# Wide halves of the first two weight units ahead of the last two token tiles, and residual reloads one by one

**Profiler page.** One profiled execution on the slowest core, in us unless ns is written; L12 is line 12 of the kernel. 1 busy time (PEld: TensorE's weight loads), 2 busy tenths in 40 slices (PEclk: granted clock), 3 DMA queues, 4 the chain that ended last, 5 costly groups with the idle time before them and its releaser, 6 DMA issues. The chain is left out here.

```text
span 4428.6 us, 46673 instructions
## 1 busy us (share of the span) xinstructions
PE 3826.3 (86%) x16385; PEld 2563.4 (58%) x16385; DVE 3139.1 (71%) x5972; ACT 954.6 (22%) x2688; POOL 1621.9 (37%) x1125
## 2 busy tenths in 40 slices
PE   6986679889789999999999996899878889988987
PEld 4875657568665444454444543676766555555554
DVE  5878778469989987797777762153899967666663
ACT  2324423111321111111111112231131111111111
POOL 4325457100015555465555542200003444444441
PEclk7997889999999999999999997989999989999998
DMA  3110046546459999999999991203549999999995
GB/s 130 58 48 1 1 156 200 183 137 231 169 213 413 413 415 409 420 416 414 415 419 417 415 387 54 90 1 110 164 191 344 417 416 417 418 417 414 419 416 209
DMA packets 350599, 1214.98 MB, mean 274 GB/s; under 512 B 24928, under 2 KB 164384, under 8 KB 263328
## 3 DMA queue, kind: packets, MB, share of 16 engines
q0 software_dynamic: 92160, 671.13, 36.3%
q1 hardware_dynamic: 254464, 527.25, 32.7%
q10 hardware_dynamic: 3744, 13.63, 0.8%
HBM read 1160.43 MB, written 51.48 MB: 274 GB/s over the span
## 5 line engine op out<-in xcount | busy, mean ns | idle before, releaser
L2188 PE MATMUL peer_bank<-h,peer_work 128*128 128x512 f32 x2560 | 1203.3, 619 | 190.0 <-POOL peer_work L1660 190.0
L1649 POOL DMA_INDIRECT ring<-in_uv,peer_idx x508 | 731.5, 1440 | 1387.3 <-DVE peer_idx L1956 967.5
L2188 PEld LDWEIGHTS peer_bank<-h,peer_work 128*128 128x128 f32 x2560 | 505.7, 199 | 770.3 <-issue 546.3
L2028 DVE CUSTOM_DVE_ANT_0 ring<-ring,peer_fb 128x1024 f32<-128x1024 f32 x508 | 656.0, 1291 | 45.1 <-DMA ring<-in_uv,peer_idx 43.6
L2179 PE MATMUL peer_bank<-peer_fTD,h 128*128 128x384 f32 (+1 forms) x2048 | 572.2, 433 | 2.5 <-ACT peer_work L1710 1.4
L2179 PE MATMUL peer_bank<-peer_fTD,peer_work 128*128 128x384 f32 (+1 forms) x2048 | 572.2, 432 | 0.0
L2000 DVE SCALAR_TENSOR_TENSOR peer_acc<-ring,peer_wts,peer_acc 128x1024 f32<-128x1024 f32 x313 | 425.5, 1359 | 200.3 <-ACT peer_wts L1722 199.9
L1660 POOL TENSOR_TENSOR peer_work<-ring,peer_work 128x384 f32<-128x384 f32 (+1 forms) x256 | 254.4, 994 | 744.6 <-ACT ring L1754 403.3
L2179 PEld LDWEIGHTS peer_bank<-peer_fTD,h 128*128 128x128 f32 x2048 | 388.9, 190 | 204.8 <-issue 58.8
L2179 PEld LDWEIGHTS peer_bank<-peer_fTD,peer_work 128*128 128x128 f32 x2048 | 389.1, 190 | 203.6 <-issue 61.7
L1754 ACT ACTIVATE ring<-peer_bank 128x384 f32<-128x384 f32 (+1 forms) x256 | 111.9, 437 | 1409.9 <-PE peer_bank L2179 1409.8
(11 more groups left out here) (287 smaller groups left out, 4981.4 us busy)
## 6 DMA issues: line engine op xcount, KB each, us to landing
h<-in_vb SPq DMA_DIRECT2D x256, 512.0 KB, 9.0
peer_work<-in_wqm SPq DMA_DIRECT2D x144, 512.0 KB, 4.3
h<-in_uT SPq DMA_DIRECT2D x128, 512.0 KB, 9.3
peer_work<-in_uT SPq DMA_DIRECT2D x128, 512.0 KB, 8.4
att_ada<-in_ada_w SPq DMA_DIRECT2D x40, 1024.0 KB, 5.1
gd<-ring SPq DMA_DIRECT2D x40, 1024.0 KB, 3.8
peer_work<-gd SPq DMA_DIRECT2D x16, 1536.0 KB, 32.6
peer_work<-gd SPq DMA_DIRECT2D x16, 1024.0 KB, 26.4
```

What stands on the lines that cost most here:

```text
L1649: nc.gpsimd.indirect_dma_start(ring[plan.slot[p]], None, core.dram[f"uv{layer}"], bass.IndirectOffsetOnAxis(ap=idx[:, g % 2, k:k + 1], axi ...
L2028: nc.vector.tensor_tensor_reduce(u, u, fb[g % 2][:], 1.0, 0.0, ALU.mult, ALU.add, dots[:, g % 2, k:k + 1]).then_inc(S["dot"], 1)
L2188: last = nc.tensor.matmul(bank[:, 2 * d + half, :], W[:, j % 3, d * P:(d + 1) * P], v_slot[j % 4][:, half * 512:half * 512 + 512], start=( ...
```

**Timings so far.**

| | before |
|---|---|
| median of 3 runs | 4435.41 us (4429.09 to 4437.91) |
| the profiled execution | 4430.48 us |
| its span, and mean granted TensorE clock | 4428.6 us, 0.939 |
| busy PE / DVE / POOL / ACT | 3826.3 / 3139.1 / 1621.9 / 954.6 us |
| projection 0, 62 to 88 us: busy PE / DVE / ACT / POOL, granted clock | 14.02 / 8.23 / 17.34 / 16.93 us, 0.58 |
| projection 1, 2724 to 2762 us: busy PE / DVE / ACT / POOL, granted clock | 12.73 / 20.81 / 26.73 / 13.23 us, 0.50 |
| projection 1, 2762 to 2850 us: the same | 80.05 / 7.11 / 9.58 / 30.15 us, 0.96 |
| end of expert phase 1 and final norm, 4380 to 4428 us: the same | 22.72 / 10.99 / 7.00 / 2.18 us, 0.79 |

**Task.**

```python
a = _rmsnorm(h, norm_mix_g[layer]) * (1.0 + sc1) + sh1
ac = _rmsnorm(hc, norm_mix_g[layer]) * (1.0 + csc1) + csh1
if layer % 2 == 0:
    y, yc = _mixer_ab(a, ac, ab_w_in[i], ...)      # begins with a @ w_in and ac @ w_in
else:
    y, yc = _mixer_ga(a, ac, ga_w_in[i], ...)      # the same
h = h + gt1 * y
f = _rmsnorm(h, norm_ffn_g[layer]) * (1.0 + sc2) + sh2
...
h = h + gt2 * _peer(f, ...)                        # layer 0: the context tokens too
return _rmsnorm(h, final_norm_g)
```

**Modification.** In a projection TensorE turns four tiles, then does the wide half (512 latent tokens) of unit 0, turns tile 4, does the wide half of unit 1, turns tile 5, waits for all low parts, and does the narrow halves (256 context tokens) of units 0 and 1. GpSimd makes the low parts in the order tiles 0 to 3, unit 0, tile 4, unit 1, tile 5. In projection 1 VectorE casts units 0 and 1 after tiles 0 and 1. At the end of an expert phase each tile of `h` is loaded back when the last block that lay in its place has been used, and no longer when all blocks are done.

```diff
-            for i in range(NT):
+            for i in range(NTX):
                 low_tokens(i)
-            for m in range(UNITS):
+            for i in range(NTX, NT):
+                low_weights(i - NTX)
+                low_tokens(i)
+            for m in range(NT - NTX, UNITS):
                 low_weights(m)
...
                 if i >= 1:
                     high_tokens(i - 1)
+                if i in (1, 2):
+                    high_weights(i - 1)
             if layer > 0:
-                high_weights(0)
                 high_tokens(NT - 1)
-                high_weights(1)
...
-            for i in range(NT):
+            def turn_tokens(i):
                 if layer > 0:
                     pe.wait_ge(s_xn, i + 1)
...
-            pe.wait_ge(s_aL, NT)
...
+            def part(n, lo, hi):
+                weights, tokens = (wH[:, n % WR], wL[:, n % WR]), (aH, aL)
+                return three_passes(pf[:, n % 2, lo // NX, 0:hi - lo], lambda x, c: weights[x][:, c, :],
+                                    lambda y, c: tokens[y][:, c, lo:hi])
+
+            for i in range(NTX):
+                turn_tokens(i)
+            pe.wait_ge(s_aL, NTX)
+            started = []
+            for n in range(WR):
+                pe.wait_ge(s_wL, n + 1)
+                started.append(part(n, 0, NX))
+                turn_tokens(NTX + n)
+            pe.wait_ge(s_aL, NT)
             for n, m in enumerate(order):
-                weights, tokens = (wH[:, n % WR], wL[:, n % WR]), (aH, aL)
-                pe.wait_ge(s_wL, n + 1)
-                if n >= 2:
+                if n < WR:
+                    last = started[n]
+                else:
+                    pe.wait_ge(s_wL, n + 1)
                     pe.wait_ge(s_fe[n % 2], n // 2)
-                for lo, hi in ((0, NX), (NX, T)):
-                    if lo < width(m):
-                        last = three_passes(pf[:, n % 2, lo // NX, 0:hi - lo], lambda x, c: weights[x][:, c, :],
-                                            lambda y, c: tokens[y][:, c, lo:hi])
+                    last = part(n, 0, NX)
+                if width(m) > NX:
+                    last = part(n, NX, T)
                 last.then_inc(s_f, 1)
...
-            sp.wait_ge(S["S"], NB)
-            sp.wait_ge(S["V"], NB)
+            def home_free(t):
+                at = plan.homes.index(t)
+                if at < 2:
+                    sp.wait_ge(S["S"], NB - 3 + at)
+                else:
+                    sp.wait_ge(S["V"], NB - 3 + at - 2)
+
             for t in plan.DT:
+                home_free(t)
                 sp.dma_start(h[:, t, :], hd[t]).then_inc(S["home"], 16)
             for g in range(ng - 1):
                 sp.wait_ge(s_store[g % 2], 16 * (g // 2 + 1))
+                home_free(plan.GT[g])
                 sp.dma_start(h[:, plan.GT[g], :], hd[plan.GT[g]]).then_inc(S["tail"], 16)
```

**Forecast.** It took the kernel as bound by each projection's starting token-tile chain and VectorE's wait for residual tiles ending each expert phase. Terms +15 +11 -8.9 = +17 us; it expected 4451 us, between 4439 and 4461.

**Effect.** The edit cost 0.51% of the run time.

| | before | after |
|---|---|---|
| median (6 runs each) | 4433.68 us | 4455.07 us |
| lowest to highest | 4429.06 to 4437.91 us | 4449.94 to 4461.69 us |
| span of the profiled execution | 4428.6 us | 4453.8 us |
| ratio, 95% interval | | 1.0051 (1.004 to 1.0061) |

A forecast was written before the change was run, and what follows sets the result against it.

The forecast's parts named there:

- The gap before the second wide half: Start of projection 0: tile 4 turned after the first wide half, second unit's low part after tile 4's; nothing overlaps.
- The size in projection 0: Projection 0: third unit starts some 12 us late, later weight casts held back about 3 us more; +15 us.
- that first half at 8.0 us: Start of projection 0: first wide half takes 8.0 us, as cold as before, ending at 90.0.
- the gates: Projection 0: VectorE receives the first unit about 18 us late, so its gates delay the next weight casts about 3 us.
- The size in projection 1: Second projection: starts its first unit the same way as the first and should lose about 11 us.
- if the clock were kept: Both projections: TensorE keeps its clock through the gaps, losses nearer 11 and 7 us, sum +9.
- The reloads: Ends of expert phases: loads of h go out during the last value blocks, both VectorE waits go; -8.9 us.
- The way in which the time might have ended on the other side: Projections: tile 4's chain runs beside the products, 6 us kept per first product; 4414 us; faster given 0.06.

**Why the forecast of a slower kernel was right.**

**The main cause.** TensorE executes its program in order, and in the changed program it turns token tile 4 only behind the first wide half and tile 5 only behind the second. All of a tile's work (eviction on ScalarE, cast on VectorE, low part on GpSimd) hangs on that turn, and GpSimd makes the second unit's low part only after tile 4's. In projection 0 this put two gaps of 7.83 and 5.54 us into TensorE, in projection 1 two of 7.83 and 5.82 us, against 6.4 us by which the first product of projection 0 came forward. With all six tiles turned ahead of the products, and nothing else of the change altered, both gaps vanished and the kernel took 4415.48 us, 18.0 us less than before, where the change took 21.4 us more. So the place of these turns, with what hangs on them, is what made it slower.

**The gap before the second wide half** was foretold from two orders together: TensorE turns tile 4 behind the first wide half, and GpSimd makes the second unit's low part behind tile 4's. Both are needed for it. Turning all tiles first removed it, as said; and with TensorE's order kept and GpSimd making both weight units' low parts ahead of tile 4's, it vanished too, the other gap stayed (5.55 us), and the kernel took 4433.72 us, even with before (ratio 1.0001, 0.9992 to 1.0011).

**The size in projection 0: forecast +15 us, measured +17.4.** The forecast put the third unit 12 us late; it was 12.8 us late (120.08 against 107.30). The sum: the first product 6.4 us sooner, gaps of 7.83, 5.54 and 0.87 us (14.2), two turns of 1.04 us that used to lie ahead of the products (2.1), the second wide half on the cold clock, 7.56 us where it took 5.44 in the kernel with all tiles turned first (2.1), the first narrow half 4.60 instead of 2.87 (1.7), less 1.1 by which the first wide half was quicker (6.92 against 8.05): 12.6. The forecast came to nearly the same with terms of other sizes: it took that first half at 8.0 us, and it had no wait before the third unit. The rest of the stage, from the third unit to the end, lost another 4.4 us (215.25 us before, 219.65 after), where 3 were forecast for the gates, the work of VectorE and ScalarE on each finished unit. ScalarE took unit 0 from TensorE at 116.4 us instead of 99.2, and VectorE's casts of later weights stand behind the gates of earlier units. TensorE's waits for low parts of weights in projection 0 were

```profile
PE proj_pf L644 <- POOL proj_wL L137: 14.3, 4, 8.5
```

before (total, times, longest), and after

```profile
PE proj_pf L646 <- POOL proj_wL L137: 25.9, 8, 8.8
PE proj_pf L646 <- POOL proj_aL L137: 5.5, 1, 5.5
```

Without the wait ahead of the first product (8.5 and 8.8) and the 7.83 and 0.87 us that are counted above, that is 5.8 us before and 8.4 us after: 2.6 us of new waits, scattered over the stage. The other 1.8 us are busy time: TensorE needed 209.60 us there for the products that took it 207.77 before. That the gates are behind the new waits is read from the order of the work; no run took them away.

**The size in projection 1: forecast +11 us, measured +13.5.** The forecast took it by likeness, without a sum. Counted from the second weight load, the third unit starts 57.25 us in before (2727.7 to 2784.95) and 70.7 us in after (2741.9 to 2812.60), so all of the loss is there: the first product 7.4 us sooner (38.3 us in, now 30.9), the gaps of 7.83 and 5.82 us (13.7), the two turns (2.1), and colder products: the first wide half 7.84 us instead of 7.13, the second 8.01 where it takes 5.44 warm, the first narrow half 4.74 instead of 2.87 (5.2 in all). That is 13.6. The weight casts that were moved between the token tiles cost next to nothing: GpSimd began tile 3's low part 25.4 us in before (2753.14) and 25.7 us in after (2767.58).

**The clock.** In the gaps the granted clock fell to its lower level, 1.2 GHz: it was 0.50 in the last 2.4 us of the gap of 7.83 us, and behind it the first 8 products take 3.78 us, in the kernel without that gap 1.98 us. From 81.6 to 120.1 us 0.78 was granted, against 0.86 in the stretch of before. The Trainium skill, "TensorE: Matmul & The Clock Gate", section "Loop structure matters more than you think", sets a loop in which each product waits for a DMA, and so runs cold, against one that keeps the products back to back; this trace agrees, though the wait here is for GpSimd. The clock is the smaller part of the loss in projection 0: 3.8 of the terms above, where the gaps are 14.2. The forecast had put its loss at 4 us in each projection, with +9 us in all if the clock were kept; it was not kept, and cost 3.8 us in projection 0 and 5.2 in projection 1.

**The reloads: forecast -8.9 us, measured -8.6**, from the last gathered tile of an expert phase to the first load of what follows (-5.1 and -3.5). With the reloads changed alone the kernel took 4425.92 us, 7.5 us less than before, and the expert blocks were not slowed. VectorE's waits for these reloads, 5.25 and 3.65 us before, were the whole of it. In that kernel the first reload of expert phase 0 went out at 2677 us instead of 2712, as the first buffers had had their last reader by then.

**The total: forecast 4451 us, measured 4455.07.** The forecast's own terms add up to +17.1 us, which on the 4435.4 us it started from is 4452.5 and not 4451. Against +17.1 the measured change was +21.4, and most of the difference is the two projections, each 2.4 or 2.5 us above its term. The way in which the time might have ended on the other side, the chain of tile 4 running beside the products, with 4414 us for it, is what the kernel with all tiles turned first does: 4415.48 us. That this is so near is in part luck: the forecast kept 6 us in each projection, and the gains were 2.0 and 7.1 us, on a kernel before that measured 4433.43 and not 4435.4.

**What to carry to other kernels.**

When an engine's program is cut so that a long piece of work may begin early, look at what the engine was feeding with the work that now stands behind it: short work that starts a long chain on other engines belongs ahead of long work that only consumes. Write down every engine's order for the first items and follow one item around; here two lists of six entries show that the second half needs GpSimd, GpSimd needs tile 4, and tile 4 needs the first half to end. And free a buffer by the last use of its own contents, not by the end of the phase: that was worth the wait that the profile put in front of the reader.

**What had not been expected of the hardware.**

With all tiles turned first, projection 0 gained only 2.0 us although its first product came 5.8 us sooner and its third unit 4.4 us sooner. ScalarE takes unit 0 from TensorE in these rows of the kernel before and of that kernel:

```profile
99.16 0.81 ACT L527 ACTIVATE ring<-proj_pf 128x768 f32<-128x768 f32 x1 [16.70 <-PE proj_pf L644]
```

```profile
99.21 0.81 ACT L530 ACTIVATE ring<-proj_pf 128x768 f32<-128x768 f32 x1 [16.90 <-PE proj_pf L646]
```

Both wide halves stand ahead of unit 0's narrow half, so its result is ready no earlier than before, and the gates that start with it keep their time. That gating chain then holds back the weight casts: behind the third unit TensorE waits 8.8 us for low parts of weights, in 6 waits, against 5.8 us in 3 waits before. Projection 1, whose first units have no gates, gained 7.1 us. That the gates bound the rest of projection 0 is read from the traces; no run took them away.

Turning tiles did not warm TensorE up for the first product. With all tiles turned first TensorE did nothing but turn them from 62 to 82.2 us:

```profile
62.00:82.20 20.20, 15.32 (x48) 7.50 (x48) 7.52 (x7) 17.16 (x48) 12.73 (x6) 0.50 0.15 52
```

It had a granted clock of 0.50 for that whole stretch, and in projection 1, where only 0.33 us lie between the last turn and the first product, the first 8 products still took 3.75 us. Between warm products the same 8 turns take 1.03 us. The Trainium skill, "TensorE: Matmul & The Clock Gate", section "Part 4: PE-mode transpose", says that the full clock does not engage for transposes. These rows agree, but the trace of the kernel before does not: there the clock, down to 0.50 from 63 us on, was back at full from 66 to 69.7 us, and TensorE did nothing but turn tiles from 62.6 to 88 us:

```profile
66.00:69.70 3.70, 2.41 (x12) 1.00 (x10) 1.32 (x2) 3.31 (x10) 2.35 (x1) 0.96 0.13 53
```

A pair of weight loads took 0.20 us in that stretch and 0.29 us on either side of it. With GpSimd making both units' low parts first, the same happened from 65.1 to 68.7 us (0.97 granted). So turns alone can bring the full clock, in two of the six traces here, and it did not last to the first product in either. Why it came in these two is not shown.
